# One more pair of the MLP by seven products, three token parts at the end, and reordered work around both

## The chip, the core and the metric

The kernel runs on one core of one Trainium2 chip. The metric is the device time of one execution in microseconds (us). Engines are named as the profile names them: PE (TensorE), PEld (its weight loads), DVE (VectorE), ACT (ScalarE), POOL (GpSimd) and SP (SyncE, which issues DMAs here). Each runs its own instructions in program order and waits on semaphores.

## What is computed

Two transformer blocks in float32 on 1024 tokens of width 1024, each with residuals and RMS norms: first a mixer (a gated convolution beside gated linear attention), then a convolutional MLP, then latent attention with 8 heads. Cut to what the change touches:

```python
def conv_mlp(h, w_up, conv_w, w_down):          # h: 1024 x 1024, D_FF = 2816
    u = dwconv3(h @ w_up, conv_w)               # width-3 convolution over tokens
    gate, val = jnp.split(u, 2, axis=-1)
    return (jax.nn.silu(gate) * val) @ w_down

x = x + rmsnorm(mixer(rmsnorm(x, g0), ...) @ w_out, g1)   # w_out belongs to the mixer
x = x + rmsnorm(conv_mlp(rmsnorm(x, g2), ...), g3)
h = h + mla_mixer(rms_norm(h, l0_norm), ...)
return rms_norm(h, final_norm)                  # the last step: one norm per token
```

## The kernel before, in words

Tensors lie transposed: 128 channels on the partitions, 1024 tokens in the free dimension. Every float32 product is made of three products in the rounded type fp32r, high by high, high by low and low by high, so each operand X needs a high part (a copy on ACT, or on POOL) and a low part (X minus high, on DVE or POOL). PE never multiplies before both parts of both operands are there.

**The MLP's up projection** has 22 pairs `p`, each of one 128-wide gate tile and one 128-wide value tile. The first `SP` = 5 pairs are done the plain way ("old" pairs): two weight units of 8 blocks, 96 matmuls of 512 tokens. For each of them DVE evacuates both tiles (`projected`, L1889), adds the two outer taps of each convolution (`taps`, L2142, two instructions a tile; ACT made the centre tap, `ff_centre`, L1494), and multiplies gate by value (`gated_unit`, L2149). The other 17 pairs are done by Winograd's form of Strassen's product on 2 by 2 blocks (gate or value, by channel half, by token half), with seven products P1 to P7 of 12 matmuls each, 84 in all. Their right operands B11, B21, B22, T1 to T4 are made once from the normalised activations: `normalised` (L2153, 8 instructions), four sums `right_sum` (L2158), high parts on ACT (`right_high`, L1529) and low parts on DVE (`right_low`, L2164). Their left operands are made for each pair: two transfers of 512 KB (`load_pair`, which waits until P4's low part of the pair before is made, because the staging buffers are free only then), four sums on DVE (`left_sums`, L2177 to L2182), and seven high (`product_high`, ACT, L1541) and low parts (`product_low`, DVE, L2170).

Seven products give four outputs by sharing sums in PSUM. ACT copies an intermediate sum out of PSUM after P1, P6 and P7 (`snap`, L1552), after which PE may go on adding to that bank with P6, P7 or P4. DVE adds the copies to the other banks (`taken_part`, L2191: C11, C22, C12); ACT copies the fourth output (`value_taken`, L1557). P3 must wait for C22. Each list is written out by hand: PE follows `SW_ORDER`, ACT and DVE follow the code, one loop turn per pair `q`. A list `LATER` says which of the right operands' jobs DVE does inside which old pair. The last old pair is multiplied in token halves so that B11 and B21 may overwrite the first half of `hh` early.

In the order of time on DVE around the start of the seven-product stage: old pairs 0 to 3 with the jobs of `LATER`, then P1's and P2's low parts, the left sums, B11's and B21's low parts, and only then can PE begin P1.

**The down projection** (L1008) follows: its first weights use the places of the last products, and its activation tiles come back from memory. **The mixer's output projection** (L885) needs low parts of the attention heads, made on POOL (L660), and of the weights.

**The last projection** (L1157) writes 8 tiles of 128 channels. Tiles 6 and 7 are multiplied in two token halves, so that the first half's norm and output can run beside the second half's products. For each half: DVE adds the residual (`last_tile`, L2535), ACT squares and scales, PE sums the squares per token (`token_sums`, L1230), ACT takes the root, DVE inverts it, PE spreads it over the partitions (`spread`, L1238), DVE copies it to SBUF for POOL (L2567), DVE multiplies the tiles (`scaled_out`, L2544; POOL two of them in the second half) and the results are stored.

## Time and profile before

| | us |
|---|---|
| median of 3 runs | 1773.44 (1772.09 to 1773.81) |
| the profiled execution's own time | 1770.6 |
| its span, first to last instruction | 1768.7 |
| PE busy | 1738.3 (98%) |
| DVE busy | 1198.1 (68%) |
| ACT busy | 789.2 (45%) |
| chain that ended last | PE 91%, DVE 4%, ACT 3% |

PE's busy time is modelled from pipelined matmuls: a 512-token matmul is listed with some 0.39 us while the next starts 0.227 us after it. So a rate is read from starts, and a stall is a gap between starts that is longer than that. The TensorE clock granted is 0.997 of full speed over the execution.

### The profile page before, as it was taken

What the parts mean: (1) busy time and instruction counts of PE and PEld (TensorE: products, weight loads), DVE (VectorE), ACT (ScalarE), POOL (GpSimd) and SP (SyncE); (2) the same over time, 40 slices, a digit from 0 to 9 for tenths busy, and PEclk for the clock granted to TensorE, in tenths of its full rate; (3) what the DMA queues carried; (4) which work ended last, traced back from release to release, by engine and by line L of the source; (5) the groups of instructions that cost most, each with busy time, mean ns of one, the idle gap of its engine ahead of it and who ended that gap; (6) DMA issues with size and microseconds to landing.
All of it is one profiled execution on the core that took longest, in us unless ns stands there. A gap on an engine that the chain in (4) does not pass through costs nothing.

```text
span 1768.7 us, 21052 instructions
## 1 busy us (share of the span) xinstructions
PE 1738.3 (98%) x8248; PEld 1429.8 (81%) x8248; DVE 1198.1 (68%) x1313; ACT 789.2 (45%) x1011; POOL 472.3 (27%) x199
## 2 busy tenths in 40 slices
PE   8999999999999999999999999999999999999997
PEld 5778888888887788888788888887888888888786
DVE  6454677859898878877764685754476767676533
ACT  5332222245335554554432443423366566665522
POOL 3457554464000000000164345122321211211150
PEclk9999999999999999999999999999999999999998
DMA  5233222145311222222364355412310111102232
GB/s 183 107 107 119 73 84 84 37 145 166 119 72 49 94 84 86 81 83 81 134 229 147 121 190 171 143 48 72 107 54 32 31 47 36 47 13 83 78 131 95
DMA packets 59434, 170.79 MB, mean 97 GB/s; under 512 B 7632, under 2 KB 8016, under 8 KB 59344
## 3 DMA queue, kind: packets, MB, share of 16 engines
q1 hardware_dynamic: 41488, 120.67, 20.7%
q10 hardware_dynamic: 17856, 48.87, 7.5%
q8 instruction: 62, 1.02, 0.2%
q14 instruction: 28, 0.23, 0.0%
HBM read 131.24 MB, written 38.27 MB: 96 GB/s over the span
## 4 chain that ended last, share of the span: by engine, by line
PE 91%; DVE 4%; ACT 3%; issue 1%; DMA 1%; POOL 0%; ACTq 0%; DVEq 0%
PE psum L690 21%; PE psum L995 17%; PE psum L1008 14%; PE psum L729 7%; PE psum L1123 5%; PE psum L1148 5%; PE psum L1157 5%; PE psum L885 5%; PE psum L1050 4%; PE psum L1137 3%; DVE ptl L2400 2%; PE psum L711 1%; ACT pth L1755 1%; PE psum L1075 1%; PE psum L743 1%
## 5 line engine op out<-in xcount | busy, mean ns | idle before, releaser
L605 POOL TENSOR_TENSOR wl<-wstage,wh 128x1024 fp32r<-128x1024 f32 x92 | 234.3, 2549 | 249.9 <-ACT wh L1278 212.1
L600 POOL TENSOR_TENSOR wh<-wstage,ones 128x1024 fp32r<-128x1024 f32 x43 | 103.0, 2395 | 462.3 <-PE psum L1123 298.7
L605 POOL TENSOR_TENSOR wx<-wstage,wx 128x1024 fp32r<-128x1024 f32 x25 | 61.5, 2458 | 495.4 <-ACT wx L1278 495.4
L690 PE MATMUL psum<-hh,wh 128*128 128x512 f32 x544 | 174.4, 402 | 0.0
L690 PE MATMUL psum<-hl,wh 128*128 128x512 f32 x544 | 168.1, 390 | 0.0
L690 PE MATMUL psum<-hh,wl 128*128 128x512 f32 x544 | 167.8, 390 | 0.0
L2142 DVE SCALAR_TENSOR_TENSOR cc<-uu,col,cc 128x1023 f32<-128x1023 f32 x88 | 115.0, 1308 | 48.6 <-ACT cc L1494 47.1
L690 PEld LDWEIGHTS psum<-hh,wh 128*128 128x128 f32 x544 | 100.3, 188 | 25.6 <-issue 4.8
L690 PEld LDWEIGHTS psum<-hh,wl 128*128 128x128 f32 x544 | 102.2, 188 | 21.7
L690 PEld LDWEIGHTS psum<-hl,wh 128*128 128x128 f32 x544 | 102.2, 188 | 21.6
L2400 DVE TENSOR_TENSOR ptl<-psum,pth 128x1024 fp32r<-128x1024 f32 x64 | 78.3, 1224 | 57.9 <-ACT pth L1755 57.8
L1755 ACT ACTIVATE pth<-psum 128x1024 fp32r<-128x1024 f32 x64 | 65.6, 1024 | 77.0 <-PE psum L1137 77.0
L1278 ACT ACTIVATE wh<-wstage 128x1024 fp32r<-128x1024 f32 x56 | 59.0, 1056 | 77.3 <-PE psum L1008 32.6
L1742 ACT ACTIVATE pp<-pp,stat 128x1024 f32<-128x1024 f32 x64 | 73.7, 1152 | 27.7 <-DVE stat L2458 27.7
L2450 DVE TENSOR_REDUCE stat<-psum 128x1 f32<-128x1024 f32 x64 | 78.2, 1221 | 4.8 <-PE psum L1123 4.1
L995 PE MATMUL psum<-hh,wh 128*128 128x512 f32 x204 | 79.7, 391 | 1.7 <-DVE wl L2170 1.7
L995 PE MATMUL psum<-hl,wh 128*128 128x512 f32 x204 | 79.4, 389 | 0.0
L995 PE MATMUL psum<-hh,wl 128*128 128x512 f32 x204 | 79.4, 389 | 0.0
L1008 PE MATMUL psum<-hh,wh 128*128 128x512 f32 x216 | 72.4, 389 | 0.0
L1137 PE MATMUL psum<-idn,pp 128*128 128x128 f32 x512 | 66.8, 274 | 4.6 <-DVE ptl L2400 4.3
L1749 ACT ACTIVATE pp<-psum,stat 128x1024 f32<-128x1024 f32 x64 | 71.0, 1110 | 0.0
L1137 PEld LDWEIGHTS psum<-idn,pp 128*128 128x128 f32 x512 | 57.9, 141 | 16.1 <-issue 10.6
(362 smaller groups left out, 4457.4 us busy)
## 6 DMA issues: line engine op xcount, KB each, us to landing
wstage<-w_units SPq DMA_DIRECT2D x161, 512.0 KB, 3.8
acts<-cc ACTq DMA_DIRECT2D x22, 512.0 KB, 2.6
hhf<-acts SPq DMA_DIRECT2D x27, 256.0 KB, 4.1
mix<-spill ACTq DMA_DIRECT2D x12, 512.0 KB, 2.6
resid<-yo SPq DMA_DIRECT2D x24, 256.0 KB, 2.2
hlf<-acts SPq DMA_DIRECT2D x17, 256.0 KB, 4.1
kq<-mix SPq DMA_DIRECT2D x16, 256.0 KB, 4.1
rstd<-gates ACTq DMA_DIRECT2D x16, 256.0 KB, 2.9
```

The source lines that it names most:

```text
L600: pool.tensor_tensor(high, stage(u), ones[:, :].unsqueeze(1).to_broadcast([P, 8, P]), ALU.mult).then_inc(w_high, 1)
L605: pool.tensor_tensor(low, stage(u), high.bitcast(F32), ALU.subtract).then_inc(w_split, 1)
L690: mm = pe.matmul(out[:, t], w[:, wslot, b, :], x[part][:, xk, t], start=start and n == 0, stop=stop and n == 2)
L729: mm = pe.matmul(out, parts[w][:, k, :], (hh, hl)[part][:, k, t], start=start and m == 0, stop=stop and m == 2)
L885: mm = pe.matmul(bank(TILE_BANK[m]), w[:, k, :], x[:, xk, t], start=k == 0 and n == 0, stop=k == KT - 1 and n == 2)
L995: mm = pe.matmul(out, w[:, k, :], x[:, k, :], start=kind in ("P1", "P2", "P5") and k == n == 0, stop=k == 3 and n == 2, skip_group_check=True)
L1008: mm = pe.matmul(bank(m), w[:, m, :], x[i % DEEP], start=k == 0 and n == 0, stop=k == FT - 1 and n == 2)
L1123: mm = pe.matmul(slot(n % 2)[:, t], a[:, g, q], b[:, t], start=m == 0, stop=m == 4)
L1137: mm = pe.transpose(slot(2)[:, k * P:(k + 1) * P], pp[:, n % 4, k * P:(k + 1) * P], idn[:, :])
L1148: mm = pe.matmul(bank(6), w[:, k, e], x[:, k, :], start=k == 0 and m == 0, stop=k == TT - 1 and m == 2)
L2142: dve.scalar_tensor_tensor(part[:, to], uu[:, 1 - s, of], tap(n), part[:, to], ALU.mult, ALU.add).then_inc(tap_sum, 1)
L2400: dve.tensor_tensor(dst, src, f32(high_), ALU.subtract).then_inc(signal, 1)
```

## The change

It has six parts.

1. `SP` goes from 5 to 4: pairs 4 to 21 are done by seven products. One old pair is gone and one seven-product pair is added. Everything that is counted from `SP` moves with it.
2. The right operands are made within three old pairs instead of four: `LATER` puts T2's sum behind T3's in pair 1 and the low parts of T1 and T3 together behind T4's sum in pair 2; ACT takes the high parts of T1 and T3 one pair earlier.
3. In the second and third seven-product pairs (`q < SP + 3`) P4's high and low parts are made before the value's centre tap and taps, and the copy after P6 (`snap(q, 1)`) stands before the gate's centre tap instead of behind it.
4. The last nine products have another order, so that no product follows at once on the one whose sum must be copied.
5. In the mixer's output projection the low part of weight unit `U_OUT + 2` is made by DVE, inside `gated_conv(3)`, instead of by POOL.
6. Tiles 6 and 7 of the last projection are multiplied in three token parts, 512, 256 and 256. `token_sums` and `spread` of one part stand inside the next part's products. POOL multiplies three tiles of the second part and two of the third; the last part's eight stores go half to SP's and half to ACT's queue.

```diff
-SP = 5
+SP = 4
@@
+SW_ORDER[-9:] = [(FT - 1, "P1"), (FT - 2, "P4"), (FT - 2, "P3"), (FT - 1, "P6"), (FT - 1, "P2"), (FT - 1, "P7"),
+                 (FT - 1, "P5"), (FT - 1, "P4"), (FT - 1, "P3")]
@@ def place_free(u)
-                return product_done(FT - 1, ("P5", "P5", "P5", "P4", "P2")[u - U_DOWN])
+                return product_done(FT - 1, ("P5", "P5", "P2", "P5", "P4")[u - U_DOWN])
@@ gpsimd
-            split_one(U_OUT + 2)
@@ tensor, the last projection
-            for half in range(2):
+            for part in range(3):
+                t = PARTS[part]
                 for m in (KT - 2, KT - 1):
...
                     for k in range(KT):
-                        if half and (m, k) == (KT - 2, 3):
-                            token_sums(0, 6)
-                        if half and (m, k) == (KT - 2, 7):
-                            spread(0, 6)
-                        mm = last_products(m, k, (half,))
+                        if part and (m, k) == (KT - 2, 6):
+                            token_sums(part - 1)
+                        if part and (m, k) == (KT - 1, 3):
+                            spread(part - 1)
+                        for n, (w, high) in enumerate(SPLIT):
+                            mm = pe.matmul(last_place(m, part), w[:, ring(U_LAST + m), k, :], head_parts(k)[high][:, t],
+                                           start=k == n == 0, stop=k == KT - 1 and n == 2)
                     mm.then_inc(half_done, 1)
@@ scalar, old pairs
+                if p == 1:
+                    right_high("T1", KT + 1, (unit_done, U_FF + 5))
                 if p == 2:
-                    right_high("T1", KT + 1, (unit_done, U_FF + 5))
-                if p == 3:
                     right_high("T3", KT + 2)
@@ scalar, loop over q
                 value_taken(q - 1)
+                early = q < SP + 3
+                if early:
+                    product_high(q, "P4")
                 sw_centre(q - 1, 1)
-                product_high(q, "P4")
+                if not early:
+                    product_high(q, "P4")
                 product_high(q, "P3")
+                if early:
+                    snap(q, 1)
                 sw_centre(q - 1, 0)
-                snap(q, 1)
+                if not early:
+                    snap(q, 1)
@@ vector
                 scaled(gc[:, :], slot(1 - j % 2), evac)
+                if j == HEADS - 1:
+                    dve.wait_ge(w_split, U_OUT + 2)
+                    first_low(U_OUT + 2)
@@
-            LATER = (((0, 1, 2, 3), (4, 5, 6, 7)), ("T1", "T3"), ("T2", "T1 low"), ("T4", "T3 low"))
+            LATER = (((0, 1, 2, 3), (4, 5, 6, 7)), ("T1", "T3 T2"), ("T4", "lows"))
@@ loop over q
+                if q < SP + 3:
+                    product_low(q, "P4")
                 taps(q - 1, 1, 0)
-                product_low(q, "P4")
+                if q >= SP + 3:
+                    product_low(q, "P4")
```

**Where instructions moved.** DVE, the last old pair ahead of the seven products, before (pair 3: evacuation, T4's sum, taps, evacuation, T3's low parts, taps, the gated product, and then P1's and P2's low parts):

```order
L1889 TENSOR_TENSOR uu<-psum,rstd 128x1024
L2158 TENSOR_TENSOR t4f<-yo 128x2048
L2142 SCALAR_TENSOR_TENSOR cc<-uu,col,cc 128x1023 x2
L1889 TENSOR_TENSOR uu<-psum,rstd 128x1024
L2164 TENSOR_TENSOR t3l<-t3f,t3h 128x1024 x2
L2142 SCALAR_TENSOR_TENSOR cc<-uu,col,cc 128x1023 x2
L2149 TENSOR_TENSOR cc<-cc 128x1024
L2170 TENSOR_TENSOR wl<-wstage,wh 128x512 x2
```

The same place in the changed kernel, where it is pair 2:

```order
L1933 TENSOR_TENSOR uu<-psum,rstd 128x1024
L2205 TENSOR_TENSOR t4f<-yo 128x2048
L2189 SCALAR_TENSOR_TENSOR cc<-uu,col,cc 128x1023 x2
L1933 TENSOR_TENSOR uu<-psum,rstd 128x1024
L2211 TENSOR_TENSOR t1l<-t1f,t1h 128x1024 x2
L2211 TENSOR_TENSOR t3l<-t3f,t3h 128x1024 x2
L2189 SCALAR_TENSOR_TENSOR cc<-uu,col,cc 128x1023 x2
L2196 TENSOR_TENSOR cc<-cc 128x1024
L2217 TENSOR_TENSOR wl<-wstage,wh 128x512 x2
```

The jobs of four pairs stand in three, so the last one carries T1's low parts too, and P1's low part follows one pair sooner.

ACT, the loop turn of the second seven-product pair (that of the third has the same order; `uu` is the copy of the fourth output; the first `cc` the value's centre tap, the second the gate's; `wh` here is P4's high part, `sw` P3's; `rstd` or `root` the copy after P6), before:

```order
L1557 ACTIVATE uu<-psum 128x512
L1494 ACTIVATE cc<-uu,col 128x1024
L1541 ACTIVATE wh<-wstage 128x512
L1541 ACTIVATE sw<-sq 128x512
L1494 ACTIVATE cc<-uu,col 128x1024
L1552 ACTIVATE rstd<-psum 128x512
```

The changed kernel, in its second (and third):

```order
L1595 ACTIVATE uu<-psum 128x512
L1579 ACTIVATE wh<-wstage 128x512
L1532 ACTIVATE cc<-uu,col 128x1024
L1579 ACTIVATE sw<-sq 128x512
L1590 ACTIVATE root<-psum 128x512
L1532 ACTIVATE cc<-uu,col 128x1024
```

P4's high part moved ahead of the value's centre tap, and the copy after P6 ahead of the gate's centre tap.

DVE at the very end, before (`y<-psum,res` adds the residual, `y<-y,psum` scales one tile by the inverse root):

```order
L2535 TENSOR_TENSOR y<-psum,res 128x512
L2544 TENSOR_TENSOR y<-y,psum 128x512 x3
L2539 RECIPROCAL stat<-stat 128x4
L2567 COPY rstd<-psum 128x512
L2544 TENSOR_TENSOR y<-y,psum 128x512 x6
```

The changed kernel, from the copy for the second part on:

```order
L2604 COPY rstd<-psum 128x256
L2598 TENSOR_TENSOR y<-y,psum 128x256 x3
L2589 TENSOR_TENSOR y<-psum,res 128x256
L2598 TENSOR_TENSOR y<-y,psum 128x256
L2593 RECIPROCAL stat<-stat 128x2
L2598 TENSOR_TENSOR y<-y,psum 128x256
L2604 COPY rstd<-psum 128x256
L2598 TENSOR_TENSOR y<-y,psum 128x256 x6
```

What follows the last residual addition is made of 256-token instructions, with two of the second part's tiles in between.

## Rows read from the trace of the kernel before

**Rows 1.** Busy time by stretch: us; busy and count of each engine; clock, DMA.

```profile
469.73:541.68 71.95, 71.95 (x319) 59.64 (x318) 71.49 (x61) 29.29 (x30) 0.00 (x0) 1.00 0.19 67
541.68:579.24 37.56, 33.50 (x144) 26.46 (x144) 32.65 (x38) 22.29 (x31) 0.00 (x0) 1.00 0.19 70
579.24:871.64 292.40, 291.62 (x1285) 241.36 (x1286) 230.66 (x287) 148.80 (x215) 2.39 (x1) 1.00 0.24 87
```

**Rows 2.** Waits of PE, 545 to 582 us, then 582 to 870: total, times, longest.

```profile
PE psum L995 <- DVE wl L2170: 1.7, 2, 1.2
PE psum L995 <- ACT rstd L1552: 1.5, 1, 1.5
...
PE psum L995 <- ACT rstd L1552: 0.8, 1, 0.8
```

**Rows 3.** Timeline of DVE up to P1's operands: start, us, instruction, idle before.

```profile
519.15 1.22 DVE L1889 TENSOR_TENSOR uu<-psum,rstd 128x1024 f32<-128x1024 f32 x1
520.28 2.28 DVE L2158 TENSOR_TENSOR t4f<-yo 128x2048 f32<-128x2048 f32 x1
...
526.13 2.35 DVE L2164 TENSOR_TENSOR t3l<-t3f,t3h 128x1024 fp32r<-128x1024 f32 x2
...
532.18 1.28 DVE L2170 TENSOR_TENSOR wl<-wstage,wh 128x512 fp32r<-128x512 f32 x2
...
535.91 4.62 DVE L2164 TENSOR_TENSOR hl<-yo,hh 128x1024 fp32r<-128x1024 f32 x4
...
542.87 2.36 DVE L2164 TENSOR_TENSOR hl<-yo,hh 128x1024 fp32r<-128x1024 f32 x2 [1.13 <-ACT hh L1529]
```

**Rows 4.** Timeline of DVE in the first three seven-product pairs.

```profile
546.19 0.68 DVE L2170 TENSOR_TENSOR wl<-wstage,wh 128x512 fp32r<-128x512 f32 x1
...
563.51 0.69 DVE L2191 TENSOR_TENSOR uu<-psum,rstd 128x512 f32<-128x512 f32 x1
...
567.78 1.89 DVE L2170 TENSOR_TENSOR wl<-sq,wh 128x512 fp32r<-128x512 f32 x3
...
578.50 1.28 DVE L2170 TENSOR_TENSOR wl<-wstage,wh 128x512 fp32r<-128x512 f32 x2
```

**Rows 5.** Timeline of ACT, then DVE, in a steady pair.

```profile
591.19 1.15 ACT L1494 ACTIVATE cc<-uu,col 128x1024 f32<-128x1024 f32 x1
593.18 0.60 ACT L1552 ACTIVATE root<-psum 128x512 f32<-128x512 f32 x1 [0.84 <-PE psum L995]
...
595.72 1.28 DVE L2170 TENSOR_TENSOR wl<-wstage,wh 128x512 fp32r<-128x512 f32 x2
```

**Rows 6.** Timeline of PE at the kernel's start.

```profile
8.67 1.19 PE L711 MATMUL psum<-hh,wh 128*128 128x512 f32 x2 [8.67 <-ACT hh L1267]
...
12.14 0.62 PE L711 MATMUL psum<-hh,wl 128*128 128x512 f32 x2
```

**Rows 7.** Timeline of DVE, then PE, at the start of the mixer's output projection.

```profile
342.28 3.45 DVE L1980 TENSOR_TENSOR conv<-conv,gc 128x1024 f32<-128x1024 f32 x1
...
348.03 0.50 PE L885 MATMUL psum<-ybh,wh 128*128 128x512 f32 x1 [0.91 <-POOL ybl L660]
```

**Rows 8.** Timeline of PE, matmuls of 256 tokens, six starts apart.

```profile
1600.01 0.28 PE L1075 MATMUL psum<-wh,cl 128*128 128x256 f32 x1
...
1600.73 0.28 PE L1075 MATMUL psum<-wh,cl 128*128 128x256 f32 x1
```

**Rows 9.** Timeline of DVE and PE behind the last product.

```profile
1755.92 0.69 DVE L2535 TENSOR_TENSOR y<-psum,res 128x512 f32<-128x512 f32 x1 [0.99 <-PE psum L1157]
...
1757.33 1.05 PE L1230 MATMUL psum<-ones,sq 128*128 128x1 f32 x8 [0.66 <-ACT sq L1850]
1758.95 1.47 PE L1238 MATMUL psum<-idn,stat 128*128 128x128 f32 x8 [0.56 <-DVE stat L2539]
...
1761.07 3.66 DVE L2544 TENSOR_TENSOR y<-y,psum 128x512 f32<-128x512 f32 x6
```

**Rows 10.** The line that issues the last eight stores: issue to landing.

```profile
DMA to landing us min/median/max: 2.0/2.6/3.0
```

More of the change, by code:

```diff
@@ L673, in _ @@
                 split_one(u)
[L675 to L678 removed]
+            for part in (1, 2):
+                t = PARTS[part]
+                pool.wait_ge(rstd_ready, 5 + part)
+                for k in range(POOL_TILES[part]):
+                    pool.wait_ge(y_scaled, k + 1)
+                    pool.tensor_tensor(y3[:, k, t], y3[:, k, t], rstd[:, t], ALU.mult).then_inc(fin_half, 1)
         @block.tensor
@@ L1220, in _, with token_sums @@
                 mm.then_inc(unit_done, 1)
-            def token_sums(half, bk):
-                pe.wait_ge(facc_step, KT - 1 + half)
+            def token_sums(part):
+                out, blocks, first = bank(STAT_BANK[part]), PART_BLOCKS[part], PARTS[part].start
+                pe.wait_ge(facc_step, KT - 1 + part)
                 for n, x in enumerate((root[:, :], sq[:, 1, :])):
                     if n:
-                        pe.wait_ge(fsq_ready, 3 * KT + 2 * half)
-                    for b in range(4):
-                        tok = slice(half * HT + b * P, half * HT + b * P + P)
-                        mm = pe.matmul(bank(bk)[:, b:b + 1], x[:, tok], ones[:, 0:1], start=n == b == 0, stop=n == 1 and b == 3,
-                                       skip_group_check=True)
-                mm.then_inc(half_sum, 1)
@@ L1234, in spread @@
-            def spread(half, bk):
-                pe.wait_ge(half_rstd, 5 + half)
-                for b in range(4):
-                    mm = pe.matmul(bank(bk)[:, b * P:b * P + P], stat[:, 2 + half, b:b + 1].to_broadcast([P, P]), idn[:, :],
-                                   start=True, stop=True)
+                        pe.wait_ge(fsq_ready, 3 * KT + 2 * part)
+                    for b in range(blocks):
+                        tok = slice(first + b * P, first + b * P + P)
+                        mm = pe.matmul(out[:, b:b + 1], x[:, tok], ones[:, 0:1], start=n == b == 0,
+                                       stop=n == 1 and b == blocks - 1, skip_group_check=True)
@@ L1240, in spread @@
+                mm.then_inc(half_sum, 1)
+            def spread(part):
+                pe.wait_ge(half_rstd, 5 + part)
+                for b in range(PART_BLOCKS[part]):
+                    mm = pe.matmul(bank(STAT_BANK[part])[:, b * P:b * P + P],
+                                   part_inverse(part)[:, b:b + 1].to_broadcast([P, P]), idn[:, :], start=True, stop=True)
                 mm.then_inc(spread_done, 1)
-            for half in range(2):
+            for part in range(3):
+                t = PARTS[part]
@@ L1253, in _ @@
                     mm.then_inc(half_done, 1)
-            token_sums(1, 7)
-            spread(1, 7)
+            token_sums(2)
+            spread(2)
         @block.scalar
```

124 lines of the change are left out of this document (79 added, 45 removed).

## The prediction

> **What bounds the kernel now.** I read the busy times by stretch first. PE is busy nearly all the time, so a microsecond comes off the end only if PE has less to issue or waits less, or if the tail behind its last product shrinks. The stretch that matters is that ahead of the seven-product stage: from 469.73 to 541.68 DVE is busy 71.49 of 71.95 us, and PE too [rows 1]. Two engines are full there at once, and an edit that takes more from PE than from DVE makes PE wait. In the next stretch, 541.68 to 579.24, PE issues 144 matmuls in 37.56 us; at 0.227 us each they want 32.7, so 4.9 us are lost. From there to 871.64 it is 0.2275 us a matmul, no loss but one [rows 1]. The waits name DVE's `wl` (left low parts) and ACT's copy `rstd`, and at the stage's end one copy, 0.8 [rows 2]. So DVE sets the pace of the first seven-product pairs.
>
> **Part 1 and 2, the pair that changes its form.** PE first: an old pair is 96 matmuls, 21.8 us, a new one 84, 19.0 us. That is 2.7 us less, if PE never waits.
>
> Now DVE ahead of P1. Old pair 3 ran from 519.15 to 532.18, 13.0 us [rows 3]. In it T4's sum (2.28) and T3's low parts (2.35) stay; less the 0.08 by which neighbours overlap they are 4.5, so 8.5 us go with the pair. Two weight units' low parts go too; they are two-input instructions on 1024 tokens like the evacuation of 1.22, or 1.14 from start to start. So DVE loses 10.8 us of work ahead of P1, PE 21.8. The difference has no cover, as DVE had no idle time. Before, P1's last operand, B11's first low piece, was ready at 535.91 + 1.2 = 537.1 [rows 3], and PE arrived about 541.6: 4.4 us to spare. Now it is ready at 526.3, and PE arrives at 541.6 - 21.8 = 519.8. PE waits 6.5 us. The three jobs squeezed into pairs 1 and 2 cost nothing of their own, since DVE does them back to back either way; ACT's high parts for them are ready earlier.
>
> Then the first pairs. With PE late, ACT's T2 high parts no longer wait for the last old pair, and DVE's 1.13 us idle before T2's low parts go [rows 3], with some 0.5 of smaller ones. So P4's low part, before at 546.19, comes at 533.7, 12.5 earlier. It releases the staging buffers, and what follows is the same chain of transfer, ACT and DVE as before: P6's low part for the next pair stood at 567.78, the third pair's P1 low part at 578.50 [rows 4]. Both come 12.5 earlier, at 555.3 and 566.0; P4's early placement saves PE's 1.5 us wait for `rstd` [rows 2] and the late transfer, but DVE, which has the same work, sets the pace, and by my walk through its queue gains 0.2. So PE starts P1 of the third pair (q = 6) near 566.5. Before, the third pair was q = 7, started at 579.24. One pair more, 19.04 us, gives 585.6.
>
> In that pair (q = 6) PE has caught up, and the edit of ACT's order costs. In a steady pair the gate's centre tap starts at 591.19 and the copy after P6 ends at 593.8, since it waits for PE [rows 5]. With the copy in front the tap starts 2.5 us later, and DVE's taps and the next P1 low part behind it. That part is made at 595.72 + 0.7 = 596.4 [rows 5] where PE needs it at 579.24 + 19.04 = 598.3: 1.9 to spare, against 2.5 and restart. PE waits 0.7. So P1 of q = 7 starts at 586.3 instead of 579.24: **+7.0 us** (5.5 to 8.5). The bounds: 3.7 if the stage's old loss (4.9 plus restart) did not come on top of the new one (rival 1), and 8.7 if also PE's clock counted.
>
> That clock: after PE's first idle time, 8.67 us long, eight matmuls took 12.14 - 8.67 = 3.47 us, 0.43 each, half rate, and then 0.23 [rows 6]. A 6.5 us wait before P1 could do it again, which costs 1.6 us. I put it at nothing. C22, made by 564.2 before [rows 4], comes 12.5 earlier, at 551.7, whatever PE's rate. PE, 8 products of 2.72 behind 526.3, is there at 548.3 and must wait 3.4 us for it before P3, and that hides the 1.6. The Trainium skill, "TensorE: Matmul & The Clock Gate", Part 1, says that the array drops to half its clock after idling and must be kept busy to come back; this trace agrees with that at its start. By that rule P1 and P2 are slow; the sum would be +7.0 with the cover and +8.6 without it.
>
> **Part 4, the last nine products.** PE's 0.8 us wait for the copy after P7 [rows 2] goes, with 0.1 of restart: P5 (2.7 us) stands between P7 and P4 and hides the copy (0.6). P3 of the pair before comes one product earlier; its C22 is made ahead of even P6's low part, so it doesn't wait. **-0.9** (-1.0 to 0). The down projection's third weight place is free sooner; no gain, as PE did not wait there.
>
> **Part 5, the output projection.** PE waits 0.91 us for POOL's `ybl` [rows 7], 1.2 with the restart. POOL now has one weight part less ahead of it. But DVE takes that part, 1.15 us, ahead of `conv`. Before, `conv`'s multiplication took 3.45 us [rows 7] where others of its size take 1.2: it stood still 2.3 us while POOL worked. In the new order POOL asks for its turn while DVE makes the weight part and goes next, so `conv` ends at 342.3 + 1.15 + 2.3 + 1.15 = 346.9 instead of 345.7. The low parts behind it then come 0.2 to 0.3 us too late at three places. So the gain of 1.2 is nearly eaten: **-0.1** (-1.2 to +0.5). The Trainium skill, "SBUF — State Buffer", section "Who interferes with whom", calls the port of these two engines an exclusive lock for a whole instruction; the 3.45 us agree. By it either turn is possible; DVE going first would give -1.2 in place of -0.1.
>
> **Part 6, three token parts.** Costs on PE: 96 matmuls of 256 tokens at 0.12 us (six starts in 0.72 [rows 8]) in place of 48 at 0.227 is +0.6; a second `token_sums` and `spread` of half the size inside the products, from eight instructions in 1.05 and 1.47 us [rows 9], +1.5. The last product ends 2.1 us later. Behind it, before: residual at 1755.92, sums 1757.33, spread 1758.95, first multiplication 1761.07, the six done at 1764.73, the end at 1768.7 [rows 9]. With half the tokens I take: addition and square 0.3 less each, sums 0.5 less, spread 0.5 less, copy 0.3 less, six multiplications 2.0 in place of 3.66. That is 3.5 less, so DVE ends 1.4 us sooner, at 1763.3. Then the stores: eight on one queue were issued over 4 us and took up to 3.0 to land [rows 10], 4.0 from DVE's end to the program's. Now they are half as large and on two queues: 2.0 and a little, say 2.9 in all, 1.1 less. **-2.5** (-3.2 to 0, the low bound if stores of 1 KB a partition are as slow as those of 2 KB).
>
> **Sum:** 7.0 - 0.9 - 0.1 - 2.5 = **+3.5 us**. On the profiled execution that is 1770.6 + 3.5 = 1774.1. The median of the runs lies 2.8 us above that execution, so I predict 1773.44 + 3.5 = **1776.9 us**.
>
> **Rivals.**
> 1. *The old start-up loss is contained in the new wait.* If PE's 6.5 us give DVE time enough that no later wait is longer than before, P1 of q = 7 starts at 526.3 + 19 products of 2.72 + 4.9 = 582.9, +3.7, and the total is +0.2: 1773.6. For it: ACT has more room. Against: DVE was busy 32.65 of 37.56 us there [rows 1]. 0.20.
> 2. *Faster.* DVE has B11's low piece ready when PE arrives, at 519.8, not at 526.3; it decides if 6 us of DVE's work ahead of P1 could vanish or slip behind P1. Then PE keeps its 2.7 us, and 2.7 + 0.9 + 0.1 + 2.5 = 6.2 less: 1767.2. Against: the order of DVE's queue and [rows 1]. 0.08.
> 3. *The tail gives nothing*, because 1 KB stores or the extra `token_sums` eat it: +6.0, 1779.4. 0.12.
> 4. *The slow clock is not hidden*, and the half-rate matmuls come again at the later waits: +1.6 to +3 more, 1778.5 to 1780. The skill's rule above is the page's name for it. 0.10.
>
> **How the numbers follow.** The forecast itself, +1.5 to +5.5, has 0.50. A measurement of this kernel tells 0.2%, 3.5 us, from no change, and +3.5 lies on that edge. So half the forecast's chance counts as slower, with rivals 3 and 4: 0.47. No change gets the other half and most of rival 1: 0.43. Faster: rival 2 and a little of rival 1, 0.10. The range, 1772.5 to 1780.5, leaves out rival 2 and the far ends of the others; the forecast's own is 1775 to 1779.
>
> **What would show it.** In the changed kernel's profile: a PE gap of about 6.5 us between the last old pair and P1, put down to DVE's `hl`; DVE without idle time up to it; a wait of about 3.4 us before P3 of the first new-form pair and about 1.4 before the next P6; 2.2 before the third pair's P1; 0.7 before the fourth's; no wait at the last P4; the `ybl` wait smaller, with small ones behind it; and about 8.5 us from the last product to the end, where it was 13. I am wrong if that first gap is under 4 us, if the waits behind it do not come, or if the tail is not shorter.

## The result and the profile after

The changed kernel takes 1776.89 us, median of 11 runs (1775.53 to 1779.24), and the kernel before in the same comparison 1773.44 (1771.31 to 1773.82). The ratio of the runs is 1.0024, 95% interval 1.0016 to 1.0033: slower, by 3.5 us between the medians, 4.3 us between the means, and 2.8 to 5.9 us by the interval. That is clear of zero, and small. The profiled execution of the changed kernel took 1776.5 us, its span 1774.7; that of before 1770.6 and 1768.7. So the two traces differ by 6.0 us and the medians by 3.5. Where the 6.0 us come from is told below, piece by piece.

PE's waits in the changed kernel, 300 to 545 us, and then 545 to 600 (total, times, longest; L1027 are the seven products, L769 and L782 products with ones that sum squares for the norms, at 463.6 and 391.7 us):

```profile
PE psum L1027 <- DVE hl L2211: 6.6, 1, 6.6
PE psum L769 <- DVE uu L2160: 0.9, 1, 0.9
PE psum L782 <- DVE root L2104: 0.7, 1, 0.7
...
PE psum L1027 <- DVE wl L2217: 3.6, 3, 2.0
PE psum L1027 <- issue: 0.7, 1, 0.7
```

The wait for `hl` is the new one, ahead of P1. Behind it the waits are no shorter than before's: up to P1 of the third pair 3.3 us for `wl` (3.6 with the one before q = 7's P1), where before had 3.2 for `wl` and `rstd` together [rows 2]. "Issue" is the wait before P3. DVE, which sets the pace, and PE (start, us, instruction, idle time before):

```profile
471.65 0.69 DVE L2160 TENSOR_TENSOR uu<-psum,rstd 128x512 f32<-128x512 f32 x1 [2.85 <-PE psum L761]
...
527.08 4.62 DVE L2211 TENSOR_TENSOR hl<-yo,hh 128x1024 fp32r<-128x1024 f32 x4
...
535.70 0.68 DVE L2217 TENSOR_TENSOR wl<-wstage,wh 128x512 fp32r<-128x512 f32 x1
...
553.01 0.69 DVE L2238 TENSOR_TENSOR uu<-psum,rstd 128x512 f32<-128x512 f32 x1
...
557.28 1.89 DVE L2217 TENSOR_TENSOR wl<-sq,wh 128x512 fp32r<-128x512 f32 x3
...
567.79 1.28 DVE L2217 TENSOR_TENSOR wl<-wstage,wh 128x512 fp32r<-128x512 f32 x2
...
584.15 2.61 DVE L2189 SCALAR_TENSOR_TENSOR cc<-uu,col,cc 128x1023 f32<-128x1023 f32 x2 [2.98 <-ACT cc L1532]
...
528.44 0.77 PE L1027 MATMUL psum<-hh,wh 128*128 128x512 f32 x1 [6.61 <-DVE hl L2211]
529.00 0.63 PE L1027 MATMUL psum<-hl,wh 128*128 128x512 f32 x1
529.43 0.63 PE L1027 MATMUL psum<-hh,wl 128*128 128x512 f32 x1
```

471.65 is the first evacuation of the stage (469.73 in [rows 1]) and serves as zero below. 527.08 is B11's low part, 535.70 P4's, 553.01 C22, 557.28 P6's for q = 5, 567.79 P1's for q = 6, 584.15 the gate's taps of q = 6 behind a centre tap that waited. On PE, P1 begins after a gap of 6.8 us and runs at half rate, 0.43 us a matmul (the 1.2 GHz level; at 2.4 GHz it is 0.227); the windows from P1 of q = 4 to P1 of q = 6, to q = 7, and to the end of the stage (clock third from the right):

```profile
528.44:568.53 40.09, 36.08 (x145) 28.74 (x145) 36.88 (x42) 22.83 (x32) 0.00 (x0) 0.93 0.19 66
568.53:588.24 19.71, 19.35 (x85) 15.69 (x85) 15.14 (x20) 9.10 (x15) 0.00 (x0) 1.00 0.23 81
588.24:879.41 291.17, 291.17 (x1284) 241.18 (x1285) 230.64 (x287) 148.45 (x214) 2.39 (x1) 1.00 0.25 87
```

From the zero to P1 of q = 7 it is 588.24 - 471.65 = 116.59 us, where before it was 579.24 - 469.73 = 109.51 [rows 1]: **+7.1**. It is made of one pair's PE work less (-2.7), the gap (+6.6), the first two pairs, which take 40.1 us where they took 37.6 [rows 1] (+2.5), and 0.7 in the third. (The rows' cut before, 541.68, lies 0.17 behind P1's first matmul, so the parts for the gap and the first two pairs are good to 0.2; their sum is not touched.) From there to the first matmul of the down projection it is 291.2 us instead of 292.2 (871.48 - 579.24; the stretch in [rows 1] runs 0.16 further), **-1.1**. At the end of the kernel, DVE's first residual addition of tile 6, its last one, and the last multiplications:

```profile
1744.85 0.69 DVE L2589 TENSOR_TENSOR y<-psum,res 128x512 f32<-128x512 f32 x1 [1.87 <-PE psum L1289]
...
1765.80 0.42 DVE L2589 TENSOR_TENSOR y<-psum,res 128x256 f32<-128x256 f32 x1
...
1768.97 2.07 DVE L2598 TENSOR_TENSOR y<-y,psum 128x256 f32<-128x256 f32 x6
```

From the last residual addition DVE needs 5.2 us to the end of its work, where before it was 8.8 [rows 9], and the program ends 8.9 us behind it (12.8 before). Before that addition, the second and third part take 1.9 us more than before's second half did: 21.0 us from 1744.85 to 1765.80, where it was 19.1 (1736.83 to 1755.92, DVE's L2535). Together **-2.0**.

That is +4.0. The other **1.9 us** lie ahead of the zero, between 363 and 471 us, in a stretch that no part touches: DVE waited 1.0 us for a residual tile at 454.8, and PE waited twice (0.9 and 0.7, for L769 and L782). Is it the change? The first evacuation of the stage in two kernels that have before's start:

```profile
471.64 0.69 DVE L2149 TENSOR_TENSOR uu<-psum,rstd 128x512 f32<-128x512 f32 x1 [2.87 <-PE psum L760]
...
471.11 0.69 DVE L2113 TENSOR_TENSOR uu<-psum,rstd 128x512 f32<-128x512 f32 x1 [2.85 <-PE psum L729]
```

These are tail_only, with part 6 alone, and short_taps_before, before with some of DVE's work left out behind this point. All twelve kernels of the experiments have it at 471.1 to 472.6, with and without part 5. It was the profiled execution of before that was 2 us ahead there: it lies 2.8 us below its kernel's median, that of the changed kernel 0.4 below. So the traces say +4.0, the medians +3.5 and the means +4.3.

### The profile page after: what moved, and what is told of

It is laid out like the page before. It is cut to its first block, busy times and chain, and to the rows that moved or that the text cites. A ratio compares the mean times of both kernels' runs of the same rounds, so it can differ in the third digit from the quotient of the medians.

```text
span 1774.7 us, 21192 instructions
## 1 busy us (share of the span) xinstructions
PE 1739.8 (98%) x8284; PEld 1430.7 (81%) x8284; DVE 1203.0 (68%) x1334; ACT 794.4 (45%) x1025; POOL 469.4 (26%) x201
## 4 chain that ended last, share of the span: by engine, by line
PE 83%; DVE 10%; ACT 3%; DMA 2%; issue 1%; POOL 0%; ACTq 0%; DVEq 0%; SPq 0%
PE psum L722 19%; PE psum L1027 17%; PE psum L1040 13%; PE psum L1155 5%; PE psum L1180 5%; PE psum L1082 4%; PE psum L761 4%; PE psum L1189 3%; PE psum L1169 3%; PE psum L917 2%; DVE cc L2189 2%; DVE ptl L2454 2%; PE psum L743 1%; ACT pth L1800 1%; PE psum L1107 1%
## 5 line engine op out<-in xcount | busy, mean ns | idle before, releaser
L722 PE MATMUL psum<-hh,wh 128*128 128x512 f32 x512 | 164.4, 402 | 0.0
L722 PE MATMUL psum<-hl,wh 128*128 128x512 f32 x512 | 158.1, 390 | 0.0
L722 PE MATMUL psum<-hh,wl 128*128 128x512 f32 x512 | 157.8, 389 | 0.0
L722 PEld LDWEIGHTS psum<-hh,wh 128*128 128x128 f32 x512 | 94.3, 188 | 24.4 <-issue 4.8
L722 PEld LDWEIGHTS psum<-hh,wl 128*128 128x128 f32 x512 | 96.1, 188 | 20.5
L722 PEld LDWEIGHTS psum<-hl,wh 128*128 128x128 f32 x512 | 96.1, 188 | 20.3
L1027 PE MATMUL psum<-hh,wh 128*128 128x512 f32 x216 | 85.7, 397 | 10.3 <-DVE hl L2211 6.6
L1027 PE MATMUL psum<-hh,wl 128*128 128x512 f32 x216 | 85.1, 394 | 0.0
L1027 PE MATMUL psum<-hl,wh 128*128 128x512 f32 x216 | 85.0, 394 | 0.0
L1040 PE MATMUL psum<-hh,wh 128*128 128x512 f32 x216 | 72.3, 389 | 0.0
```

Of the source, the lines that this page charges most:

```text
L722: mm = pe.matmul(out[:, t], w[:, wslot, b, :], x[part][:, xk, t], start=start and n == 0, stop=stop and n == 2)
L1027: mm = pe.matmul(out, w[:, k, :], x[:, k, :], start=kind in ("P1", "P2", "P5") and k == n == 0, stop=k == 3 and n == 2, skip_group_check=True)
L1040: mm = pe.matmul(bank(m), w[:, m, :], x[i % DEEP], start=k == 0 and n == 0, stop=k == FT - 1 and n == 2)
```

## Experiments

All times are medians of the device time; "before" is the kernel before, timed on the same chip beside it. The difference is that of the medians; the ratio is taken over all runs and need not agree with it to the last tenth. "To q = 7" is the time from the stage's first evacuation to the first matmul of P1 of q = 7, from the profile.

| kernel | us | before | difference | ratio (95%) | to q = 7 |
|---|---|---|---|---|---|
| changed | 1776.89 | 1773.44 | +3.5 | 1.0024 (1.0016 to 1.0033) | 116.6 |
| start_only | 1781.40 | 1773.04 | +8.4 | 1.0046 (1.0033 to 1.0060) | 118.3 |
| end_only | 1769.18 | 1773.04 | -3.9 | 0.9981 (0.9972 to 0.9990) | 109.5 |
| tail_only | 1770.62 | 1773.04 | -2.4 | 0.9985 (0.9976 to 0.9994) | 109.5 |
| postponed | 1778.47 | 1773.04 | +5.4 | 1.0035 (1.0022 to 1.0049) | 117.7 |
| short_taps_after | 1768.17 | 1773.21 | -5.0 | 0.9968 (0.9956 to 0.9980) | 110.0 |
| short_taps_before | 1773.25 | 1773.21 | 0.0 | 1.0001 (0.9992 to 1.0010) | 109.6 |
| filled | 1770.11 | 1773.21 | -3.1 | 0.9981 (0.9972 to 0.9990) | 109.6 |
| copy_behind | 1776.09 | 1773.21 | +2.9 | 1.0015 (1.0006 to 1.0024) | 116.0 |
| refilled | 1767.01 | 1773.08 | -6.1 | 0.9967 (0.9956 to 0.9978) | 106.9 |
| refilled_early | 1766.61 | 1773.08 | -6.5 | 0.9963 (0.9951 to 0.9975) | 106.6 |
| refilled4 | 1775.13 | 1773.08 | +2.1 | 1.0013 (1.0004 to 1.0023) | 114.9 |
| part5_only | 1772.00 | 1771.78 | +0.2 | 1.0002 (0.9993 to 1.0011) | 109.5 |

The last column repeats to 0.1 us in every kernel that has before's start (109.5 to 109.6), so it resolves tenths where the times resolve microseconds.

### start_only: parts 1 to 3 alone

The diff of the front up to the last nine products, plus the two loops over `q`; nothing of `SW_ORDER[-9:]`, `U_OUT + 2` and the last projection.

> Parts 1 to 3 of the change alone (SP = 4, the jobs of LATER in three old pairs, P4 and the copy after P6 ahead in two pairs); the last nine products, the output projection and the last projection as before. Queue theory (DVE's queue has 10.8 us less work ahead of P1 while PE has 21.8 less, and every later start in the first pairs hangs on the same queue): +7.0 us against before, 5.5 to 8.5; P1 of q = 7 starts some 7 us later than before's third pair. Rival, the old start-up loss is contained in the new wait: +3.7. A third theory, that half rate after the gap adds to it: +8.6 or more. About the 1.9 us that the changed kernel's profiled execution lost between 363 and 470 us: if the mixer's output projection (part 5) makes them, none are here; if they are chance between executions (transfers that land at other times), this kernel's profile can show anything between -1 and +2 there, and the timed ratio doesn't have them.

+8.4 us (5.9 to 10.6 by the interval). The containment rival's +3.7 is out. The time alone doesn't tell the queue theory's +7.0 from the third theory's +8.6; the profile does. DVE's queue is the changed kernel's, and P1's gap is 6.8 us in both, but PE's clock went another way. In PE's rows, P3's wait, half rate behind it, and P1 of q = 6 with matmuls 0.43 us apart:

```profile
554.44 0.47 PE L995 MATMUL psum<-hh,sw 128*128 128x512 f32 x1 [2.14 <-issue]
...
558.23 0.63 PE L995 MATMUL psum<-hh,sw 128*128 128x512 f32 x1
558.66 0.68 PE L995 MATMUL psum<-hh,wh 128*128 128x512 f32 x1
...
569.16 0.69 PE L995 MATMUL psum<-hh,wh 128*128 128x512 f32 x1 [1.87 <-DVE wl L2177]
...
570.50 0.63 PE L995 MATMUL psum<-hh,wh 128*128 128x512 f32 x1
570.93 0.63 PE L995 MATMUL psum<-hl,wh 128*128 128x512 f32 x1
```

In the windows from P1 of q = 4 to q = 6 and from q = 6 to q = 7 the granted clock was 0.92 in both, where the changed kernel had 0.93 and 1.00:

```profile
528.94:569.16 40.22, 36.21 (x144) 28.78 (x144) 36.78 (x42) 22.89 (x32) 0.00 (x0) 0.92 0.19 66
569.16:590.42 21.26, 20.91 (x84) 16.82 (x84) 15.13 (x20) 9.21 (x15) 0.00 (x0) 0.92 0.20 75
```

So the clock fell three times here. Behind P1's gap half rate lost 1.3 us, and P3's wait was longer by as much. Behind P3's wait it lost 1.5 us, and P6's first matmul (558.66) came without a wait for `wl`, where the changed kernel waited 1.25 us. Both falls are hidden by waits that DVE's queue sets: the first two pairs take 40.2 us, as in the changed kernel (40.1). Behind the wait before q = 6's P1 nothing hides the fall: that pair takes 21.3 us instead of 19.7, 1.6 more. That is the third theory at one place, where no wait follows. In the changed kernel's profiled execution the same wait, with 2.4 us between starts, left the clock at full rate. Of the five runs two took 1780.0 and 1780.3, three 1781.4 to 1782.2, and the profiled one is the slowest.

### end_only and tail_only: parts 4 and 6, part 6 alone

end_only is before with the new `SW_ORDER[-9:]`, `place_free` and the three token parts; tail_only has the token parts alone.

> Parts 4 and 6 alone with SP = 5: the order of the last nine products and the three token parts. By the terms of the prediction -0.9 and -2.5, together -3.4 us against before (-4.2 to 0): no wait before the last P4, and about 9 us from the last residual addition to the end instead of 12.8. Rival (the tail gives nothing, since small stores and the second token_sums and spread eat it): -0.9. If the two ends' gains and the start's loss are independent, start_only and end_only add to the +3.45 of the whole change.

> Part 6 alone with SP = 5: three token parts in the last projection. Prediction's term -2.5 us (-3.2 to 0). The changed kernel's trace has the last residual addition 1.9 us later from the start of tile 6 and the end 3.9 sooner behind it, which gives -2.0. Rival, the tail gives nothing: 0. The difference to end_only is part 4, -0.9 by the prediction.

-3.9 and -2.4 us. In both profiles the end of the program lies 8.7 us behind the last residual addition. The stage from q = 7 to the down projection takes 291.2 us in end_only and 292.3 in tail_only, so part 4 is worth 1.1 (1.4 by the medians, far inside their intervals). The rival that the tail gives nothing is out.

### postponed: P1 on time, the same work behind it

```diff
             product_low(SP, "P2")
-            left_sums(SP)
             right_low("B11", 0, 1)
             right_low("B21", 0, 1)
+            left_sums(SP)
...
             product_low(SP, "P4")
+            taps(SP - 2, 1, 1)
+            gated_unit(SP - 2)
```

> The changed kernel with another order on DVE ahead of P1: the value taps and the gated product of the last old pair before P1 (3.8 us) stand behind P4's low part, and the four left sums (2.5 us) behind B11's and B21's low parts; ACT's store of that pair moves with it. P1's operands are ready at about 522 instead of 528.4 in the changed kernel's time, where PE arrives at 521.7. Theory of throughput (DVE has the same work up to the third pair's P1, so the wait is only handed on): the gap before P1 falls from 6.8 us to under 1, waits before P6, P4 and P3 grow by about as much, P1 of q = 6 starts within 1 us of where it did, and the time is within 1.5 us of the changed kernel's, that is +2 to +4 against before. Rival theory of latency (what counts is how late P1 starts): 6 us less than the changed kernel, that is about -2.5 against before.

PE's rows with a wait, and DVE's P1 low part for q = 6:

```profile
522.37 0.47 PE L1027 MATMUL psum<-hh,wh 128*128 128x512 f32 x1 [0.37 <-DVE hl L2213]
...
530.64 0.47 PE L1027 MATMUL psum<-hh,wh 128*128 128x512 f32 x1 [2.55 <-ACT root L1590]
...
539.94 0.47 PE L1027 MATMUL psum<-t3h,wh 128*128 128x512 f32 x1 [1.99 <-issue]
...
555.14 0.47 PE L1027 MATMUL psum<-hh,sw 128*128 128x512 f32 x1 [3.14 <-issue]
...
569.86 0.50 PE L1027 MATMUL psum<-hh,wh 128*128 128x512 f32 x1 [1.95 <-DVE wl L2219]
...
569.13 1.28 DVE L2219 TENSOR_TENSOR wl<-wstage,wh 128x512 fp32r<-128x512 f32 x2
```

P1 starts 50.6 us from the zero, 6.2 sooner than in the changed kernel. The microseconds come back behind it: steps of 2.9, 2.4 and 3.5 us between starts where 0.23 is usual, two stretches of half rate behind the first and the third of them, and P1's low part for q = 6 stands at 569.13 - 471.82 = 97.3 us from the zero, 96.1 in the changed kernel. It is 1.2 us later, P1 of q = 7 1.1 later, and the difference to before 1.9 larger; the theory of throughput had put the first within 1 and the last within 1.5. The theory that P1's start is what counts asked for 6 us less and is refuted. Here a wait of PE ahead of a queue that is late as a whole could be placed elsewhere, not removed.

### short_taps_after and short_taps_before: less work on DVE

```diff
+                    if p in (1, 2):
+                        to, of = slice(1, 9), slice(0, 8)
                     dve.scalar_tensor_tensor(part[:, to], uu[:, 1 - s, of], tap(n), part[:, to], ALU.mult,
```

> The changed kernel, but DVE's two outer taps of the value and gate tiles of old pairs 1 and 2 are added on 8 tokens instead of 1023 (that part of the computation is left out), so DVE has some 9.5 us less work ahead of P1; PE, ACT and the transfers have the same. Queue theory: the gap before P1 goes (6.8 us), what is left of the 9.5 goes into the waits before P6 and the third pair's P1, and the fourth pair's P1 comes 8 to 9.5 us earlier: about 1768 us. Theory that the waits behind the first gap come from PE, ACT or transfers: only the gap goes, 6.6 us, about 1770.

> The kernel before with the same cut (the outer taps of old pairs 1 and 2 on 8 tokens only, left out otherwise). There DVE reaches P1's operands 4.4 us before PE needs them, and T2's low parts wait for ACT, which waits for PE's last old pair; so 9.5 us less ahead of P1 can't move what follows T2: queue theory says 0 to -1 us against before. If every microsecond of DVE's queue counts in this stage, some -4 (the whole start-up loss). With short_taps_after this gives what one more seven-product pair would be worth if DVE were not in the way: about -5 us with the two ends' gains, where it is +3.5 as the kernels stand.

Both kernels leave out part of the computation, and only their times are of use. What is left out is 8.4 us of DVE's work, not 9.5: B11's first low part starts 47.0 us from the zero (519.45 - 472.43) instead of 55.4, since a tap on 8 tokens still takes 0.25 us. The changed kernel falls by 8.7 us to 1768.17, the kernel before by nothing. So the same 8.4 us ahead of P1 are free in the one and bind in the other. In the changed kernel's version there is no gap before P1 left, and P1's low part for q = 6, and PE behind it:

```profile
560.32 1.28 DVE L2219 TENSOR_TENSOR wl<-wstage,wh 128x512 fp32r<-128x512 f32 x2
...
561.06 0.50 PE L1027 MATMUL psum<-hh,wh 128*128 128x512 f32 x1 [2.05 <-DVE wl L2219]
...
562.03 0.63 PE L1027 MATMUL psum<-hh,wh 128*128 128x512 f32 x1
562.46 0.63 PE L1027 MATMUL psum<-hl,wh 128*128 128x512 f32 x1
```

560.32 - 472.43 = 87.9 us from the zero instead of 96.1: 8.2 sooner, all of the 8.4 and more than the gap of 6.8. So the waits behind the gap hang on DVE's queue too. In this execution the clock fell at that P1 (the matmul at 562.46 starts 0.43 us behind the one ahead), which costs 1.6, so that P1 of q = 7 comes 6.6 us sooner and not 8 or more; with 1770.4 us it is the slowest of its six runs. The difference of the two short kernels, 5.1 us, is what the change would bring if DVE were not in the way; the expectation was 5.

### copy_behind: the copy after P6 in its old place

```diff
                 product_high(q, "P3")
-                if early:
-                    snap(q, 1)
                 sw_centre(q - 1, 0)
-                if not early:
-                    snap(q, 1)
+                snap(q, 1)
```

> The changed kernel with the copy after P6 (snap) behind the gate's centre tap again, P4's early placement kept. The prediction's term: the copy ahead costs 0.7 us of waiting before the fourth pair's P1, because the centre tap and DVE's taps stand behind PE's P6. Undone, the fourth pair's P1 should start 0.7 us sooner after the third's, DVE's 3.0 us of idle time before those taps should be gone, and the time fall by 0.7 us against the changed kernel. Rival: the copy in front is needed (P4 waits for it, up to 1.5 us as in the kernel before), and undoing it costs 0.5 to 1.

The time to q = 7 falls by 0.6 us, the difference to before from 3.5 to 2.9. DVE's gate taps of q = 6 and PE's rows:

```profile
581.88 2.60 DVE L2186 SCALAR_TENSOR_TENSOR cc<-uu,col,cc 128x1023 f32<-128x1023 f32 x2 [0.50 <-ACT cc L1532]
...
565.26 0.47 PE L1027 MATMUL psum<-t3h,wh 128*128 128x512 f32 x1 [1.27 <-ACT rstd L1590]
...
568.75 0.50 PE L1027 MATMUL psum<-hh,wh 128*128 128x512 f32 x1 [0.49 <-DVE wl L2214]
...
587.92 0.39 PE L1027 MATMUL psum<-hh,wh 128*128 128x512 f32 x1
```

The 3.0 us of idle time ahead of those taps are 0.5 now, and P1 of q = 7 follows P7 of q = 6 without a wait. The `rstd` wait of [rows 2] is back, 1.27 us ahead of P7 (its right operand is `t3h`) and not of P4, as the expectation has it. It only takes from the wait before q = 6's P1, which is 0.5 instead of 2.0. So placing P4 early takes 0.2 us off that wait of 1.5; what made it vanish in the changed kernel is the copy's place. The term of 0.7 was right. The times alone don't tell 0.6 us from nothing.

### filled, refilled, refilled_early: DVE's idle time in the first pair

Built on end_only (`SP` = 5). filled puts T4's parts ahead of T2's and both evacuations of pair 4 ahead of q = 6's weights. refilled goes on; its diff against end_only, but for the list of what is made in which order:

```diff
 scalar
+            right_high("T4", KT + 4, (sw_lo, made("B11", 1)))
+            product_high(SP, "P7")
+            product_high(SP, "P4")
             right_high("T2", KT + 3, (unit_done, U_SW))
             snap(SP, 0)
-            product_high(SP, "P7")
-            product_high(SP, "P4")
-            right_high("T4", KT + 4, (sw_lo, made("B11", 1)))
-            snap(SP, 1)
-            product_high(SP + 1, "P1")
             old_centre(SP - 1, 0)
+            product_high(SP + 1, "P1")
             product_high(SP + 1, "P2")
+            snap(SP, 1)
 vector
+            right_low("T4", 0, 1)
+            product_low(SP, "P7")
+            product_low(SP, "P4")
             right_low("T2", 0, 1)
-            product_low(SP, "P7")
-            product_low(SP, "P4")
-            right_low("T4", 0, 1)
             projected(SP - 1, 0)
+            projected(SP - 1, 1)
             product_low(SP + 1, "P1")
             product_low(SP + 1, "P2")
-            projected(SP - 1, 1)
+            taps(SP - 1, 0, 0)
             right_low("B22", 0, 1)
-            taps(SP - 1, 0, 0)
```

> end_only (SP = 5, parts 4 and 6) with another order in the first seven-product pair: T4's high and low parts ahead of T2's, which fills DVE's 1.13 us idle in front of T2's low parts, and the last old pair's value evacuation ahead of the low parts of q = 6's P1 and P2, which fills 0.7 and 0.9 us of waiting for ACT. Queue theory: DVE gets to q = 6's P6 low part some 2.5 to 3 us sooner, PE's losses there (4.7 us in all before) shrink to about 2, and the time falls by 2.5 us against end_only, to about 1766.7. Rival (ACT's copies and the transfers set the pace there): the waits only move, less than 0.5 us.

> end_only with the first seven-product pair re-ordered so that the next pair's transfer starts sooner: T4's high parts first, then P7's and P4's ahead of T2's on ACT; T4's, P7's and P4's low parts ahead of T2's on DVE; both evacuations of the last old pair ahead of q = 6's P1 and P2 low parts; ACT's copy after P6 behind the high parts of those. In filled DVE's idle time only moved: it waited 2.3 us for ACT, which waited for the transfer, which waits for P4's low part (3.8 us from that part's end to the weights' arrival). Theory (DVE's queue and the transfer behind P4's low part together set the pace): P4's low part comes some 2 us sooner, DVE's idle time of 3 us goes, PE's waits of 4.7 us in the first three pairs shrink to about 2, and the time is 2 to 3 us below end_only, 4 to 6 below before. Rival (PE's own copies, the rstd wait of 1.5, and the later pairs set it): less than 1 us below end_only.

> refilled with P4's high and low parts early in the second and third seven-product pairs (as in part 3 of the change), the copy after P6 left behind the centre tap. It starts the transfer for the next pair 2.6 us sooner there. If that transfer still bounds the third pair's P1, 0.5 to 1 us below refilled; if DVE's queue does, nothing.

filled gained nothing against end_only (109.6 us to q = 7, as before); the expectation of 2.5 was wrong. DVE's idle time moved into one piece in front of P1's low part, put down to ACT, which waited for the transfer:

```profile
549.76 0.69 DVE L2208 TENSOR_TENSOR wl<-wstage,wh 128x512 fp32r<-128x512 f32 x1
...
554.97 0.69 DVE L2208 TENSOR_TENSOR wl<-wstage,wh 128x512 fp32r<-128x512 f32 x1 [2.26 <-ACT wh L1580]
...
554.31 0.63 ACT L1580 ACTIVATE wh<-wstage 128x512 fp32r<-128x512 f32 x1 [0.99 <-DMA wstage<-w_units]
```

The transfer starts when P4's low part is made (549.76 to 550.4 here), and ACT's copy of its weights starts 3.9 us later. With T4 in front P4's low part stands 77.2 us from the zero, where before it was 76.5 ([rows 4], less 469.73): I had filled the idle time with work that held the transfer back. In refilled, P4's comes first; DVE's rows, and PE's waits from 545 to 600 us:

```profile
546.53 0.68 DVE L2208 TENSOR_TENSOR wl<-wstage,wh 128x512 fp32r<-128x512 f32 x1
...
552.37 1.29 DVE L2208 TENSOR_TENSOR wl<-wstage,wh 128x512 fp32r<-128x512 f32 x2 [0.61 <-ACT wh L1580]
...
PE psum L1028 <- ACT rstd L1591: 1.5, 1, 1.5
PE psum L1028 <- DVE wl L2208: 0.5, 1, 0.5
```

P4's low part stands 74.9 us from the zero, 1.6 sooner than before, and P1's for q = 6 follows with 0.6 us of idle time. Two of PE's four waits up to q = 7's P1 are gone, those before P3 and before q = 6's P6. To q = 7 it is 106.9, 2.7 less, and the time is 2.2 below end_only: 1767.0, **6.1 us below before and so 9.5 below the changed kernel**. refilled changes several places of the order at once, so the 2.2 us belong to all of them; that P4's low part comes sooner is what its trace shows of them. The early P4 of refilled_early gives another 0.2 us to q = 7 (106.6); the times (0.4) can't show it.

### refilled4: the same order with SP = 4

> The same re-ordering on the changed kernel (SP = 4), with the copy after P6 behind the centre tap as in copy_behind. The gap before P1 (6.8 us) doesn't depend on it and stays. DVE had 1.8 us of idle time there that it can fill, so the third pair's P1 comes 1 to 2 us sooner and the time falls to 1774 to 1775: still slower than refilled by 7 us or more. If an order can make up for the missing cover, it would come within 2 us of before's 1773.2 or below.

1775.13. The gap before P1 stays, 6.73 us in its list of waits:

```profile
529.08 0.77 PE L1027 MATMUL psum<-hh,wh 128*128 128x512 f32 x1 [6.73 <-DVE hl L2208]
...
564.38 0.47 PE L1027 MATMUL psum<-t3h,wh 128*128 128x512 f32 x1 [1.26 <-ACT rstd L1590]
```

To q = 7 it is 114.9, 1.1 less than copy_behind. So the order gains there too, but it doesn't give back what the fifth old pair's cover gives: refilled4 is 8.5 us slower than refilled_early, which has the same order of the start with `SP` = 5, and 8.1 slower than refilled. Of other orders with `SP` = 4 only postponed was tried, and it was slower.

### part5_only

> Part 5 alone on the kernel before: the low part of the output projection's weight unit made by DVE instead of POOL. Prediction's term: -0.1 us (-1.2 to +0.5), because the saved wait of 0.91 for POOL's low part comes back as three small ones. The timed parts so far don't quite add: +8.4 for parts 1 to 3 and -3.9 for parts 4 and 6 give +4.5, where the whole is +3.5 to +3.8. If part 5 is what is missing, it is -0.7 to -1.2 here; if it is nothing, the sum's remainder is spread of the runs, above all of those in which the clock falls again behind a later wait.

+0.2 us. DVE's multiplication of `conv`, and PE's rows behind a short break in the output projection, where before had one of 0.91 [rows 7]:

```profile
343.69 3.42 DVE L1982 TENSOR_TENSOR conv<-conv,gc 128x1024 f32<-128x1024 f32 x1
...
349.52 0.50 PE L884 MATMUL psum<-yah,wh 128*128 128x512 f32 x1
...
351.79 0.50 PE L884 MATMUL psum<-ybh,wh 128*128 128x512 f32 x1
...
354.14 0.50 PE L884 MATMUL psum<-ybh,wh 128*128 128x512 f32 x1
...
356.50 0.50 PE L884 MATMUL psum<-yah,wy 128*128 128x512 f32 x1
```

Each of the four starts some 0.1 to 0.2 late instead, 0.65 us together, where the one step before was 1.07 too long. POOL's first `ybl` part starts at 343.47, ahead of `conv`, and `conv` takes 3.42 us, as before (3.45): POOL still goes first, as the prediction had it, and `conv` ends 1.1 us later behind the evacuation ahead of it. A gain of 0.4 us on PE is less than these times can show. The remainder between the parts (+8.4 - 3.9 + 0.2 = +4.7) and the whole (+3.5) lies inside the intervals; start_only's third fall of the clock, 1.6 us that the changed kernel's trace doesn't have, would account for it and more, if most of its runs have it.

## Why the prediction came out

The time was predicted at 1776.9 and is 1776.89. The agreement to the hundredth is chance: the terms sum to +3.5, the trace to +4.0, the means to +4.3, and the interval is 2.8 to 5.9. The mechanism is not chance, as the terms show one by one.

- **The gap before P1**, forecast 6.5 with DVE busy up to it: 6.8 (6.6 of waiting), DVE 56.40 us busy of 56.79. Right.
- **P4's low part 12.5 us sooner than before**, and P6's and the third pair's P1's after it: less the zero they stand at 64.1, 85.6 and 96.1 us; forecast 64.0, 85.6, 96.3. Right, and postponed and short_taps_after show that they hang on DVE's queue.
- **The waits for `wl`**, forecast 1.4 before q = 5's P6 and 2.2 before q = 6's P1: 1.25 and 2.0. Right.
- **The wait before P3**, forecast 3.4 less 1.6 of slow clock: a gap 0.9 us over the usual step in the changed kernel, because not 8 but some 13 matmuls ran at half rate, 2.7 us lost. The two add to 3.6, as they do in start_only (2.3 and 1.3). The prediction's own numbers give 3.6 too: eight products of 2.72 us behind 526.3 end at 548.1, not at the 548.3 that it used. That the clock is hidden by the wait for C22 was right in the changed kernel. The Trainium skill's rule on the clock in "TensorE: Matmul & The Clock Gate", Part 1, says that idling brings the array to half its clock; this trace agrees, at 0.43 us a matmul behind the gap of 6.8 us.
- **+0.7 for the copy ahead of the centre tap**: 0.7 in the changed kernel, 0.6 given back by copy_behind. Right in size. But the prediction had P4's early placement save the 1.5 us wait for `rstd`; with that alone (copy_behind) the wait is 1.27, so it was the copy ahead that saved it, and PE gained nothing from it. It was a loss that the change could have left out.
- **The clock at the later waits** (rival 4) was set up as another case with a price of its own. The changed kernel's trace doesn't show it, and that trace may not be typical: its granted clock was 0.997 over the execution, and in nine of the eleven runs it was 0.994 to 0.996. It happened at q = 6's P1 in the profiled executions of start_only and short_taps_after, and behind waits inside the first two pairs in those of start_only and postponed, but not in that of copy_behind. The forecast of the start, +7.0, is the trace's +7.1 without it. How many of the timed runs of the changed kernel have it is not shown; so rival 4 is refuted for one execution and open for the median.
- **The last nine products**, -0.9: -1.1 by the trace and -1.4 by the medians. Right.
- **The output projection**, -0.1: +0.2, nothing. Right, with POOL first and the small losses where its late parts were expected, at four places and not three.
- **The three token parts**, -2.5: -2.4 measured alone, -2.0 in the changed kernel's trace. PE costs 1.9 (2.1 forecast), DVE gives 3.6 (3.5). The stores gave 0.3 instead of 1.1: from DVE's end to the program's it was 4.0 us [rows 9] and is 3.7. Half the bytes on two queues land hardly sooner: ACT's four took 2.5 to 2.9 us and SP's 2.6 to 2.8, against 2.0 to 3.0 for eight of twice the size [rows 10]. The last issue follows DVE's end within 0.6 us in both kernels (1765.3 behind 1764.7, 1771.5 behind 1771.0), so there was little time of issue to save. The Trainium skill, "DMA: Bandwidth & Descriptors", "Issuing engines are not separate DMA queues", says that a second issuing engine saves only time of issue; this trace agrees. This was the term that I sized wrong. That the whole term still came to -2.0 or -2.4 for a forecast of -2.5 is in part luck: PE's cost was 0.2 smaller than forecast.
- **The start's bounds** don't fit together in the prediction: the range is 5.5 to 8.5, its named ends are 3.7 and 8.7, and 8.6 stands further down. Nothing hangs on it, as +7.1 and start_only's +8.8 by its trace (118.3 - 109.5) lie apart from 3.7 either way.
- **Rival 1**, the old loss contained in the new wait, is refuted by start_only and the waits of the changed kernel. **Rival 2**, DVE in time for P1, is what short_taps_after makes true: the kernel is then 5.1 us faster than before's version of the same cut, where the rival forecast 6.2 for the change. **Rival 3** is refuted by tail_only.

## What to carry to other kernels

A product with fewer multiplications is paid for by the engine that prepares its operands, and here that bill comes before the first product: taking away a plain pair takes 21.8 us of cover from PE's side and only 10.8 us of work from DVE's. Before shortening the bound engine's work ahead of a stage, compare what both engines lose there, and count on from the first gap to the point where the queue has caught up. When a stage starts late, look for the operand whose completion starts the next transfer, and put that first in the queue: the order built around it was worth 2.2 us here, and filling idle time without it nothing.

## What the runs showed of the hardware

- The clock's fall behind a short wait isn't the same in each execution. Behind a step of 2.4 us between starts (566.10 to 568.53) the changed kernel kept 0.227 us a matmul, and so did postponed behind steps of 2.4 and 2.3 us (539.94, 569.86); behind 2.3 us (566.90 to 569.16) start_only ran 8 matmuls at 0.43, and behind 2.4 us (558.62 to 561.06) short_taps_after ran some 7. Steps of 2.5 us (start_only, 554.44), 2.9 and 3.5 us (postponed) were followed by half rate, steps of 1.1 and 1.6 us (changed kernel, 553.81 and 558.02) were not.
- Half rate cost nothing here where a later wait is set by another engine: 1.3 and 1.5 us of it in start_only's first two pairs, and 2.7 in the changed kernel's, left the two pairs at 40.2 and 40.1 us. With no wait behind it, it cost 1.6 us.
- The runs of the changed kernel spread over 3.7 us (1775.5 to 1779.2) and those of before beside them over 2.5; but before's other series spread over 3.1 to 6.1 us, so the spread can't be laid to the clock.
- Two executions of programs that are the same up to there reach one place, 470 us from the start, up to 2 us apart (469.7 against 471.1 to 472.6). A difference of two spans must be cut at a common place ahead of the change, or it says more than the change does.
